# The first strided step's queries made from high and low parts, the low parts by POOL

**Profiler page.** The page is one execution under the profiler, slowest core; times in us unless marked ns, Lnnn a source line. Parts: engine busy times, 40 slices in busy tenths (PEclk is TensorE's granted clock), DMA queues, the critical chain, the costliest instruction groups (busy, mean ns, idle before and its releaser), DMA issues.

```text
span 333.3 us, 6479 instructions; the slowest of 8 cores (331.3 to 333.3 us)
## 1 busy us (share of the span) xinstructions
PE 319.3 (96%) x2737; PEld 264.3 (79%) x2737; DVE 198.9 (60%) x353; ACT 115.2 (35%) x224; POOL 84.0 (25%) x53
## 2 busy tenths in 40 slices
PE   3999999999999999999999999999999999999992
PEld 3979877878788888878899988888658977887651
DVE  0244564989858975997697732221447776555244
ACT  1103445335132615331535722221712743343110
POOL 0020626182936575385622000000010000000001
PEclk9999999999999999999999999999999999999997
DMA  7999999999971606162439799999999999997001
GB/s 166 312 337 326 344 331 335 323 341 328 348 231 65 253 1 254 22 232 102 150 112 287 290 328 328 320 334 334 332 366 317 345 333 328 359 317 270 0 0 31
DMA packets 13291, 84.44 MB, mean 253 GB/s; under 512 B 1616, under 2 KB 2384, under 8 KB 4048
## 3 DMA queue, kind: packets, MB, share of 16 engines
q1 hardware_dynamic: 13184, 83.91, 75.5%
q10 hardware_dynamic: 80, 0.13, 0.1%
HBM read 83.77 MB, written 0.26 MB: 252 GB/s over the span
## 4 chain that ended last, share of the span: by engine, by line
PE 67%; issue 23%; DMA 5%; SPq 2%; DVE 1%; POOL 0%; POOLq 0%; ACT 0%; DVEq 0%
PE bank L584 9%; PE bank L585 9%; PE bank L586 9%; DMA ring<-in_w 5%; PE bank L732 5%; PE bank L568 3%; PE bank L598 3%; PE bank L740 2%; PE bank L674 2%; PE bank L607 2%; PE bank L675 2%; PE bank L676 2%; PE bank L608 2%; PE bank L609 2%; PE bank L811 2%
## 5 line engine op out<-in xcount | busy, mean ns | idle before, releaser
L1153 DVE TENSOR_TENSOR ring_low<-ring,wh 128x1024 fp32r<-128x1024 f32 x34 | 56.9, 1707 | 21.5 <-ACT wh L975 21.3
L975 ACT ACTIVATE wh<-ring 128x1024 fp32r<-128x1024 f32 x50 | 50.3, 1048 | 6.1 <-DMA ring<-in_w 6.1
L584 PE MATMUL bank<-inputs,wh 128*128 128x512 f32 x128 | 51.6, 403 | 0.0
L585 PE MATMUL bank<-inputs,wh 128*128 128x512 f32 x128 | 50.7, 396 | 0.0
L586 PE MATMUL bank<-inputs,ring_low 128*128 128x512 f32 x128 | 50.5, 395 | 0.0
L1444 POOL TENSOR_TENSOR ring_low<-ring,wh 128x1024 fp32r<-128x1024 f32 x16 | 45.4, 2858 | 10.8 <-ACT wh L975 10.8
L1458 POOL TENSOR_TENSOR krot<-krot 128x512 f32<-128x512 f32 x16 | 24.9, 1553 | 43.9 <-DVE krot L1183 43.9
L584 PEld LDWEIGHTS bank<-inputs,wh 128*128 128x128 f32 x128 | 24.0, 188 | 6.2 <-issue 0.8
L998 ACT ACTIVATE p<-p,stats 128x128 f32<-128x128 f32 (+1 forms) x24 | 9.9, 413 | 54.5 <-DVE stats L1216 54.5
L586 PEld LDWEIGHTS bank<-inputs,ring_low 128*128 128x128 f32 x128 | 24.1, 188 | 5.8
L585 PEld LDWEIGHTS bank<-inputs,wh 128*128 128x128 f32 x128 | 24.1, 188 | 5.1
(11 more groups left out here) (187 smaller groups left out, 633.6 us busy)
## 6 DMA issues: line engine op xcount, KB each, us to landing
ring<-in_w SPq DMA_DIRECT2D x52, 1024.0 KB, 17.1
later<-in_w SPq DMA_DIRECT2D x18, 1024.0 KB, 16.3
xnat<-in_xnat SPq DMA_DIRECT2D x1, 2048.0 KB, 17.8
norms<-in_norms SPq DMA_DIRECT2D x1, 1921.0 KB, 12.7
xrest<-in_xt SPq DMA_DIRECT2D x2, 632.0 KB, 24.2
ring<-in_first SPq DMA_DIRECT2D x4, 256.0 KB, 6.4
ring<-in_w SPq DMA_DIRECT2D x2, 512.0 KB, 9.1
later<-in_w SPq DMA_DIRECT2D x2, 512.0 KB, 24.4
```

Source lines behind the costliest of these rows:

```text
L584: mm(o, high[:, k, cs], inputs[:, :, 0, k, :], start=k == 0, stop=False)
L585: mm(o, high[:, k, cs], inputs[:, :, 1, k, :], start=False, stop=False)
L975: act_(wh[m % SPLITS][:, hs], slot(n)[:, hs], ACT.Copy).then_inc(high_ready, 1)
L1153: tt(slot_low(n)[:, hs], slot(n)[:, hs], wh[m % SPLITS][:, hs].bitcast(F32), ALU.subtract).then_inc(low_dve, 1)
```

**Starting point.**

| | before |
|---|---|
| median of the executions | 336.1 us (335.56 to 354.01) |
| the profiled execution, its own time | 335.56 us |
| its span on the slowest core | 333.3 us |
| PE busy | 319.3 us (96%) |
| weight loads of PE | 264.3 us (79%) |
| DVE busy | 198.9 us (60%) |
| ACT busy | 115.2 us (35%) |
| POOL busy | 84.0 us (25%) |
| DMA, mean rate | 253 GB/s |

**Task.**

```python
DILATION_PAIRS = ((128, 1), (512, 4), (2048, 16))   # (window, dilation) of the three groups
qkv = (h @ w_in).reshape(B_, S_, N_GROUPS, 3, HEADS_PER_GROUP, HEAD_DIM)
q = rotary(qkv[:, :, :, 0], cos, sin) * (HEAD_DIM ** -0.5)
k = rotary(qkv[:, :, :, 1], cos, sin)
v = qkv[:, :, :, 2]
for g, (window, dilation) in enumerate(DILATION_PAIRS):
    o, lse = dilated_window_group(q[:, :, g], k[:, :, g], v[:, :, g], window, dilation)
...
```

**Change tried.** The queries of step 4 become three products, as those of the later steps are. Chunk `q4` joins `SPLIT`, which then begins q1, k4, q4, q5, k5, q6, k6. ACT makes its high part in two halves around the exponentials of step 1, and POOL its low part ahead of `add_local(3)`, the sum of the rotated keys of step 3.

```diff
 SPLIT = [n for n, (what, c) in enumerate(ORDER)
-         if what in ("local", "gate") or what == "k" and c >= LOCALS or what == "q" and (c == 1 or c > LOCALS)]
+         if what in ("local", "gate") or what == "k" and c >= LOCALS or what == "q" and (c == 1 or c >= LOCALS)]
@@ low_parts
-        by = "pool" if what == "q" and c > LOCALS or (what, c) == ("local", 0) else "dve"
+        by = "pool" if what == "q" and c >= LOCALS or (what, c) == ("local", 0) else "dve"
@@ scalar
             high_half(1, 1)
+            high_half(2, 0)
             exps(1)
+            high_half(2, 1)
             exps(2)
@@ gpsimd
             for a in range(4):
                 low_inputs(a)
+            low(2)
             add_local(3)
```

**Forecast.** The prediction took PE to bound the kernel where the change acts. A net loss of 4.65 us from the wait for k4's buffer, with the 0.67 us saving already counted, gave 340.8 us, between 338.5 and 342.9.

**Outcome.** The kernel now needs 2.0% more time.

The kernel after the change takes 343.01 us (median of 6 runs, 342.55 to 344.14); the kernel before, run beside it, 336.47 us. The ratio is 1.0199, 95% interval 1.0178 to 1.0220: slower by some 6.7 us.

What follows compares the result with a forecast made beforehand.

Steps and rivals of the forecast that it cites:

- The saving on PE: Step 4's queries on PE: q4 as three products takes 2.78 us instead of 3.45 in float32, saving 0.67 us.
- POOL's new low part: POOL's added work on q4, about 4.7 us, fits between 48.9 and 53.7 us, before PE needs it.
- PE's keys: PE gets the bank for step 5's keys at 62.3 + 1.1 + 6.95 = 70.4 us instead of 65.75.
- So PE gets its keys' bank at ... a net loss of 4.65 us: At step 5's keys: 4.65 us lost, saving already counted; PE waits for nothing else later, so nothing gives it back.
- The other side: If k5's wait for k4's buffer came early enough to stay off the path, the saving alone would stand, 335.4 us.

**Why the prediction was right in its cause and too low in its size.**

The change made the kernel slower by some 6.7 us (336.47 to 343.01 us, ratio 1.0199); the prediction was 340.8 us with a range up to 342.9.

**The main cause** is the rotation of three buffers for high parts. The new split chunk q4 moves the keys of step 5 (k5) one place on, from the buffer of q1, long free, to the buffer of k4, which PE reads until 62.4 us. ACT has to wait for that, DVE waits for ACT, and PE starts the keys of step 5 at 70.55 instead of 65.75 us. The clock of PE has fallen to half by then, which costs 2.27 us more. With the buffers of q4 and k4 exchanged and all else kept, the ratio fell from 1.0199 to 1.0026; with that wait alone put into the kernel before, it rose to 1.0227. The prediction named the buffer and the wait, but not the clock.

- **The saving on PE** was said to be 0.67 us, 3.45 us against 2.78. The product of q4 took 2.78 us. Right.
- **POOL's new low part**, that of q4, was to fit from 48.9 to 53.7 us. It ran from 48.97 to 53.83 us, and PE did not wait for it. Right.
- **PE's keys** were to start at 70.4 instead of 65.75 us, by ACT's 1.1 us and DVE's 6.95 us behind the end of PE's use. They started at 70.55. Right to 0.15 us: that step was a chain of measured pieces with one of them (DVE's low part of k5, 2.36 us without POOL beside it instead of 3.23) corrected.
- **"So PE gets its keys' bank at ... a net loss of 4.65 us", and nothing more.** This is the step that failed. It took PE's pace behind the wait as unchanged. PE had been idle for 5.45 us, the granted clock fell from 1.00 to 0.50, 1.2 GHz, before it could start, and the next twelve matmuls took 5.17 us instead of 2.90: 2.27 us. The Trainium skill, TensorE: Matmul & The Clock Gate, section "Wait — 56ns, not 53.3ns?", puts the pace of 512 columns at the lower clock at 426.7 ns; this trace agrees, with 0.43 us. With 22 spare matmuls put into the idle time, PE started the keys as long after ACT as without them (8.1 us), the clock stayed at 1.00, and the ratio was 1.0135 instead of 1.0199, that is 2.2 us less. The missing term is thus shown by a run. With it the sum would be 336.1 + 4.65 + 2.27 = 343.0 us.
- **The profile of before held the warning.** PE's last matmul ends there at 327.8 us, 5.5 us ahead of the end of the span, an idle time as long as the one that the change made. Windows of that tail (stretch, its length, PE, weight loads, DVE, ACT and POOL busy, PE's clock, DMA share, GB/s):

```profile
326.00:328.00 2.00, 0.86 (x6) 0.69 (x6) 1.21 (x5) 0.00 (x0) 0.00 (x0) 1.00 0.00 0
328.00:330.00 2.00, 0.00 (x0) 0.00 (x0) 1.48 (x3) 0.00 (x0) 0.99 (x1) 0.90 0.00 0
330.00:332.00 2.00, 0.00 (x0) 0.00 (x0) 0.16 (x1) 0.00 (x0) 0.00 (x0) 0.50 0.29 65
```

  The clock went through 0.90 to 0.50 while PE was idle. It cost nothing there, as no matmul came behind it.
- **The start of the kernel is no proof of the opposite.** PE waits 4.1 us for its first data there, and the clock reads 1.00 in every window. But the same matmuls (L540) went at half their later pace, 7 against 13 in 2 us, with PE busy throughout:

```profile
10.00:12.00 2.00, 2.00 (x7) 2.00 (x7) 0.13 (x1) 0.72 (x1) 0.00 (x0) 1.00 1.13 368
12.00:14.00 2.00, 2.00 (x13) 2.00 (x13) 0.97 (x1) 0.13 (x1) 0.00 (x0) 1.00 0.96 244
```

  What set that pace no run shows; the reading of 1.00 alone does not settle it.
- **The other side**, 335.4 us if the wait stayed off the path, would not have come either. With the buffers exchanged, and so the wait off the path, the kernel took 336.04 us against 335.38, ratio 1.0026, where 335.4 us would be 0.998. DVE's low part of k5 took 4.62 us, against 3.23 before, as POOL was at work on its own low part (of q5) for the first 3.5 us of it instead of 1.0 us, and PE waited 1.47 us. The Trainium skill, GPSIMD Engine Reference, section "1. Specifications", says that POOL shares its SBUF interfaces with VectorE, with contention where a DVE instruction has two SBUF inputs. These subtractions have two, and the trace agrees: two halves take DVE 2.36 us alone, 3.23 us with POOL beside them for 1.0 us, and 4.62 us with POOL beside them for 3.5 us. This part is argued from the traces, not tested by itself.

**What to carry to other kernels.**

A chunk added to a rotation of buffers moves every later chunk to another buffer: write down, for each user behind it, whose release it now waits for and when that comes. Here the order k4, q4, q5, k5 made the fifth chunk wait for the second, which is used in two parts with other work between them.

When a forecast has TensorE idle for microseconds, price the work behind the idle time too: here an idle time of 5.45 us cost 7.7 us. Look for the granted clock wherever the profile already has such an idle time, the end of the kernel included. And where DVE and POOL share the subtraction of low parts, time saved on a third engine can push the two on top of each other.

**What the runs showed of the hardware that was not expected.**

The clock fell within an idle time of 5.45 us, and of 5.42 us in the kernel with the wait alone, but not within those of 1.47 and 0.38 us. After PE resumed it ran twelve matmuls at or near half speed in one kernel and thirteen in the other. In the first 12 us of the kernel before, matmuls went at half their later pace although the clock read 1.00. Filling the idle time with work that nobody reads made the kernel 2.2 us faster. POOL's subtraction suffers beside DVE as well: its two halves took 4.74 us in the kernel after, where DVE was idle, and 5.73 us with the buffers exchanged, where DVE's subtraction ran beside them for 3.5 us.
